# Products of constants in seven of TensorE's waits, and an earlier clear of an expert buffer, in a two-block transformer kernel

## The chip, the cores and the metric

The kernel runs on one core of one Trainium2 chip. The metric is the device time of one execution in microseconds; the median of three runs is compared. TensorE (PE in the profile), VectorE (DVE), ScalarE (ACT), GpSimd (POOL) and SyncE (SP) each run their own list of instructions in the order in which it is written and meet through semaphores.

## The reference

The input is 256 tokens by 1024 channels. The first block is modulated normalisation, a causal convolution beside latent attention, an output projection, and a mixture of 32 experts of which each token takes two. The second block has two layers, each of feed-forward, mixer, feed-forward and a gated embedding; the first mixer is a gated recurrent unit (RG-LRU), the second a causal pooling.

```python
x = first_block(x, c, positions, ...)     # conv + attention, then hier_moe
for i in range(DEPTH_2):                  # DEPTH_2 = 2
    h = h + 0.5 * swiglu(rms_norm_2(h, ffn1_norm[i]), ...)
    hn = rms_norm_2(h, mix_norm[i])
    m = rglru_mixer(hn, ...) if i % 2 == 0 else pool_mixer(hn, ...)
    h = h + m
    h = h + 0.5 * swiglu(rms_norm_2(h, ffn2_norm[i]), ...)
    gate = sigmoid(rms_norm_2(h, ple_norm[i]) @ ple_w_gate[i])
    h = h + gate * (p[i] @ ple_w_proj[i])
return rms_norm_2(h, final_norm)
```

## The kernel before

The order of all work is written out by hand, one function per engine. Channels lie on the 128 partitions and the 256 tokens on the free axis, in 8 chunks of 128 channels. A weight block of 128 x 2048 numbers arrives in one of four `raw` buffers (SyncE's queue), ScalarE copies its upper part into `w_hi` (L1187), VectorE computes the rest `w_lo` (L1637), and TensorE multiplies both; a split pair comes free when TensorE has used it (`w_used`), and splits run three blocks ahead (`ahead`, `splits`).

The places that matter here, in order of time:

- Routing. After the output projection TensorE forms router logits and the two sums of squares (`sums_of_chunks(mix, "x", 2)`, L562 and L564). VectorE then makes the per-token root (`token_roots`, L1651 to L1663), and a long chain of small steps that picks two experts. TensorE waits for `"chosen"` (L1959), forms five small rank products (L874 to L881), then `choose(0, k)` gathers tokens per expert (L893, 32 products with 64 columns), and `gate_up(0)` (L911) starts the experts. GpSimd clears `other_w`, a third expert buffer of 128 x 6144, (L2447) after it has seen those sums of squares, and later fills it by indirect DMA (L2455).
- The end of the experts. `down(15)` (L943), then ScalarE and VectorE make `block_hi` and `block_lo` (L1420, L2092), then `combine(15)` (L956) and the first feed-forward.
- The mixer `lru`. `two_column_products`, `sums_of_squares`, `column_product(("lru_in", 2), 2)`, `spread_root` (L570), then a wait for VectorE's copy of the spread root (L1679), then the products `lru_in` 3 to 9 and two groups of gate products (L1078).
- The scan. ScalarE and VectorE run `scan_half(0)` and `scan_half(1)`; TensorE's five `row_product(("lru_out", j), ...)` (L484 to L486) wait for `y_lo` of chunks 2j and 2j + 1, and from j = 3 on also for weight splits that stand behind both halves of the scan in ScalarE's and VectorE's order (four, then one more that waits for TensorE's `lru_out` 3). VectorE's `add_banks` (L2105) stands behind those.
- `ffn2_0`. TensorE's first two units (L511, L512) wait chunk by chunk for `h_lo` (L1684).
- `pool_mix`. After the sums of squares TensorE waits for `by_token` (L2375 on VectorE, L1603 on ScalarE), then forms the window products (L1149, L1152).

The feed-forward names its splits ahead as well; after units 0 and 1 of `ffn1_0` TensorE waits for the split of unit 2.

Of the kernel before, what the change touches and what calls it, by code (L numbers as in the profile page):

```python
# [67 lines left out]
PER_BUFFER = 3 * SLOT  # L68
# [112 lines left out]
def build(nc, a, consts, out):  # L181

    ctx = ExitStack()
    with ctx:
# [118 lines left out]
        def scratch(size):  # L303
            x = arena[:, spot[0]:spot[0] + size]
            spot[0] += size
            assert spot[0] <= ARENA
            return x
# [30 lines left out]
        pt = p_t.rearrange("p (b h t) -> p b h t", b=3, h=HEADS)  # L338

        spot[0] = 0  # L340
        chosen = [scratch(KD * SET).rearrange("p (k n) -> p k n", k=KD) for _ in range(2)]
        moe_c = scratch(M_END)
        gated_hot = [scratch(TT * SET).rearrange("p (t n) -> p t n", t=TT) for _ in range(2)]
        hidden_t = [scratch(2 * TURN).rearrange("p (k n) -> p k n", k=2) for _ in range(2)]
        hidden = [hid[:, n, 0:2 * P] for n in range(2)]
# [12 lines left out]
        route_c = var[:, 0:NR]  # L358
        TURN_BANK = (5, 7, 6, 0)
        index_f = scratch(TURNS)  # L360
        other_w = scratch(PER_BUFFER)
        with nc.sbuf_tensor("index_i", [P, TURNS], I32) as index_i:
            pass
        count, m_e, end_e, first_e = (x[:, 0, :] for x in (m_all, blk, end_all, place))
# [116 lines left out]
        def tensor_program(T_):  # L481
            def product3(dst, w, x, first, last, check=True):
                (wh, wl), (xh, xl) = w, x
                T_.matmul(dst, wh, xh, start=first, stop=False, skip_group_check=not check)  # L484
                T_.matmul(dst, wh, xl, start=False, stop=False, skip_group_check=not check)  # L485
                return T_.matmul(dst, wl, xh, start=False, stop=last, skip_group_check=not check)  # L486

            def await_split(i):
                T_.wait_ge(hi_made.sem, hi_made.at(i))
# [67 lines left out]
            def sums_of_chunks(st, key, b):  # L557
                T_.wait_ge(st.pool.sem, st.pool.at((key, KD - 2)))
                T_.wait_ge(st.act.sem, st.act.at((key, "sq", KD - 1)))
                sq = squares_of(st)  # L560
                for t in range(TT):
                    T_.matmul(bank[b][:, t:t + 1], sq[:, 0, t * P:(t + 1) * P], ones[:, 0:1],  # L562
                              start=True, stop=False)
                    last = T_.matmul(bank[b][:, t:t + 1], sq[:, KD - 1, t * P:(t + 1) * P],  # L564
                                     ones[:, 0:1], start=False, stop=True)
                last.then_inc(st.pe.sem, st.pe.up((key, "sum")))

            def spread_root(st, key, b, diagonals=tmp_a):
                T_.wait_ge(st.dve.sem, st.dve.at((key, "diag")))
                T_.matmul(pair(b)[:, 0, :], ones[:, :], diagonals, start=True, stop=True).then_inc(  # L570
                    st.pe.sem, st.pe.up((key, "spread")))
# [282 lines left out]
            for k in range(KD):  # L854
# [8 lines left out]
                for t in range(TT):  # L863
# [3 lines left out]
                    if k % 4 == 3:  # L867
                        last.then_inc(moe.pe.sem, moe.pe.up(("turned", n)))
            sums_of_chunks(mix, "x", 2)

            T_.wait_ge(moe_c_in.sem, 16)
# [59 lines left out]
            def down(p):  # L932
                T_.wait_ge(moe.act.sem, moe.act.at(("hidden_t", p)))
                if p:
                    T_.wait_ge(moe.dve.sem, moe.dve.at(("block_lo", p - 1)))
                for b in (2 * p, 2 * p + 1):
                    T_.wait_ge(expert_in[b % 4][2].sem, expert_in[b % 4][2].at(b))
                if p:
                    T_.wait_ge(other_in[1].sem, other_in[1].at(p))
                for half in range(2):  # L940
                    for k in range(2):
                        for n, (_, w) in enumerate(weights_of(p)):
                            last = T_.matmul(  # L943
                                bank[2 + half][n * SLOTS:(n + 1) * SLOTS, :],
                                hidden_t[p % 2][:, k, n * SLOTS:(n + 1) * SLOTS],
                                w[:, k, half * 512:(half + 1) * 512], start=k == 0, stop=k == 1,
                                skip_group_check=True)
                last.then_inc(moe.pe.sem, moe.pe.up(("down", p)))
# [22 lines left out]
            for p in range(TURNS):  # L971
                gate_up(p)
                turn_hot(p)
                if p:
                    combine(p - 1)
                turn_hidden(p)
                T_.wait_ge(moe.dve.sem, moe.dve.at(("slot_gate", p)))
                for k in chunks_of(p)[2:] + chunks_of(p)[0:2]:
                    if k == chunks_of(p)[0]:
                        T_.wait_ge(moe.act.sem, moe.act.at(("hidden_t", p)))  # L980
                    choose(set_of(p) + 1, k)
                down(p)
            combine(TURNS - 1)

            def feed_forward(name, turn=None):
# [100 lines left out]
            sums_of_squares(lru, "x", 3)  # L1086
            column_product(("lru_in", 2), 2)
            spread_root(lru, "x", 3)
            T_.wait_ge(lru.dve.sem, lru.dve.at(("x", "rstd")))
            column_product(("lru_in", 3), 3)  # L1090
            T_.wait_ge(lru.dve.sem, lru.dve.at(("evac", 0)))
# [15 lines left out]
            T_.wait_ge(lru.dve.sem, lru.dve.at(("evac", 6)))  # L1107
            column_product(("lru_in", 9), 2)
            T_.wait_ge(lru.act.sem, lru.act.at(("ig", KR - 1)))
            for j in range(KR // 2):  # L1110
                T_.wait_ge(lru.dve.sem, lru.dve.at(("y_lo", 2 * j + 1)))
                row_product(("lru_out", j), [a_hi[:, 2 * j + c, :] for c in range(2)],
                            [a_lo[:, 2 * j + c, :] for c in range(2)], j == 0, j == KR // 2 - 1,
                            lru.pe)

            feed_forward("ffn2_0", lambda: turn_p(0, ffn["ffn2_0"]))
            embedding(0)
            feed_forward("ffn1_1")
# [21 lines left out]
            T_.wait_ge(st.pool.sem, st.pool.at(("x", KD - 1)))  # L1140
            sums_of_squares(st, "x", 4)
            T_.wait_ge(means_in.sem, 16)
            for g in range(len(WINDOWS)):
                who = st.dve if g % 2 == 0 else st.act
                T_.wait_ge(who.sem, who.at(("by_token", g)))
                for m in range(2):
                    at = slice((2 * g + m) * P, (2 * g + m + 1) * P)
                    dst = pair(4 + g)[:, m, :]
                    T_.matmul(dst[:, 0:P + REACH], by_token[:, 0, at],  # L1149
                              means[:, g, 0:P + REACH], start=m == 0, stop=False,  # L1150
                              skip_group_check=True)
                    last = T_.matmul(dst[:, P:T], by_token[:, 1, at], means[:, g, P + REACH:],  # L1152
                                     start=False, stop=True, skip_group_check=True)
                last.then_inc(st.pe.sem, st.pe.up(("group", g)))
# [1248 lines left out]
        def gpsimd_program(G):  # L2403
# [38 lines left out]
                    mix.pool.sem, mix.pool.up(("scaled", c)))  # L2442
            G.wait_ge(attn.pe.sem, attn.pe.at(("y", HEADS // 2 - 1)))
            G.dma_start(moe_c, a["moe_constants"]).then_inc(moe_c_in.sem, moe_c_in.up("all", 16))
            add_squares(mix, KD - 1)
            G.wait_ge(mix.pe.sem, mix.pe.at(("x", "sum")))
            G.memset(other_w, 0.0).then_inc(moe.pool.sem, moe.pool.up("cleared"))  # L2447
            G.wait_ge(moe.dve.sem, moe.dve.at("index"))
            G.wait_ge(moe.pool.sem, moe.pool.at("cleared"))
            for p in range(1, TURNS):  # L2450
# [208 lines left out]
```

## Time and profile before

| | |
|---|---|
| median of three runs | 1565.97 us (1564.42 to 1570.62) |
| the profiled execution | 1569.87 us, its span 1568.2 us |
| mean granted TensorE clock | 0.937 |
| busy | PE 1406.2 us (90%), DVE 921.5, ACT 669.1, POOL 126.2 |
| DMA | 317.79 MB at a mean of 203 GB/s |

### The profile page before, as it was taken

The page shows a single profiled execution, that of the slowest core. Times are in us where ns is not written, and L with a number is a line of the kernel's source. Part 1 is how long each engine was busy: PE and PEld are TensorE (multiplying, and loading weights), DVE is VectorE, ACT ScalarE, POOL GpSimd, SP SyncE. Part 2 cuts the span into 40 slices and gives each one's busy share as a digit, 9 for nine tenths or more (in the row PEclk, how much of TensorE's full clock was granted, in tenths as well). Part 3 has the DMA queues.
Part 4 walks back from the last instruction along what each step waited for, and adds up shares of the span by engine and source line. Part 5 has one row for each costly group of instructions (what it writes and reads, how often), then busy time and mean ns, then how long its engine had stood idle before and what let it go on. Part 6 is the DMA issues. An engine that isn't in the chain of part 4 may idle for free.

```text
span 1568.2 us, 23295 instructions
## 1 busy us (share of the span) xinstructions
PE 1406.2 (90%) x9593; PEld 1129.0 (72%) x9593; DVE 921.5 (59%) x1482; ACT 669.1 (43%) x993; POOL 126.2 (8%) x142
## 2 busy tenths in 40 slices
PE   5797687899989899999893899999799998999995
PEld 2774447454545488889893888889688888888884
DVE  3514334522232378876865778865778767788663
ACT  2432252111111255555356455554555556455542
POOL 1001102011111010001000100000100004000001
PEclk8888778799999999999997899999899999999997
DMA  7341266599999645546620445555345554455520
GB/s 297 147 161 55 109 277 272 217 417 396 410 389 399 268 183 189 199 177 238 239 81 27 148 162 205 191 188 188 122 162 188 188 188 161 162 195 188 190 106 27
DMA packets 48749, 317.79 MB, mean 203 GB/s; under 512 B 9923, under 2 KB 9924, under 8 KB 11396
## 3 DMA queue, kind: packets, MB, share of 16 engines
q1 hardware_dynamic: 42464, 307.12, 51.8%
q0 software_dynamic: 4704, 4.58, 0.9%
q10 hardware_dynamic: 1476, 4.61, 0.8%
q8 instruction: 76, 1.25, 0.3%
q14 instruction: 29, 0.24, 0.0%
HBM read 359.26 MB, written 1.05 MB: 230 GB/s over the span
## 4 chain that ended last, share of the span: by engine, by line
PE 81%; DVE 6%; DMA 6%; ACT 4%; issue 2%; POOL 1%; ACTq 0%; POOLq 0%; DVEq 0%
PE psum L511 32%; PE psum L512 16%; PE psum L911 7%; DMA arena<-in_experts_gate_up,index_i 4%; PE psum L484 4%; PE psum L485 3%; PE psum L486 3%; PE psum L943 2%; DVE w_lo L1637 2%; PE psum L581 2%; PE psum L702 1%; PE psum L1078 1%; PE psum L893 1%; PE psum L956 1%; DMA raw<-in_stream 1%
## 5 line engine op out<-in xcount | busy, mean ns | idle before, releaser
L511 PE MATMUL psum<-a_both,w_hi 128*128 128x512 f32 x1408 | 503.5, 402 | 7.6 <-DVE a_both L1684 7.6
L1637 DVE TENSOR_TENSOR w_lo<-raw,w_hi 128x2048 fp32r<-128x2048 f32 x168 | 382.0, 2286 | 136.6 <-ACT w_hi L1187 136.6
L512 PE MATMUL psum<-a_both,w_lo 128*128 128x256 f32 x1408 | 397.4, 282 | 0.0
L1187 ACT ACTIVATE w_hi<-raw 128x2048 fp32r<-128x2048 f32 x168 | 317.0, 1901 | 49.6 <-PE psum L486 43.9
L511 PEld LDWEIGHTS psum<-a_both,w_hi 128*128 128x128 f32 x1408 | 267.2, 190 | 74.6 <-issue 9.1
L512 PEld LDWEIGHTS psum<-a_both,w_lo 128*128 128x128 f32 x1408 | 268.9, 191 | 0.1
L511 PE MATMUL psum<-h_all,w_hi 128*128 128x512 f32 x704 | 244.6, 392 | 0.0
L484 PE MATMUL psum<-a_both,w_hi 128*128 128x256 f32 (+1 forms) x560 | 166.0, 296 | 49.9 <-issue 20.8
L512 PE MATMUL psum<-h_all,w_lo 128*128 128x256 f32 x704 | 197.0, 280 | 0.0
L485 PE MATMUL psum<-a_both,w_hi 128*128 128x256 f32 (+1 forms) x560 | 163.8, 292 | 0.0
L486 PE MATMUL psum<-a_both,w_lo 128*128 128x256 f32 (+1 forms) x560 | 163.3, 292 | 0.0
L511 PEld LDWEIGHTS psum<-h_all,w_hi 128*128 128x128 f32 x704 | 132.2, 188 | 29.3
L484 PEld LDWEIGHTS psum<-a_both,w_hi 128*128 128x128 f32 (+1 forms) x560 | 112.2, 200 | 52.6 <-issue 34.7
L512 PEld LDWEIGHTS psum<-h_all,w_lo 128*128 128x128 f32 x704 | 132.3, 188 | 0.0
L2412 POOL TENSOR_TENSOR dense_squares<-dense_squares 128x256 f32<-128x256 f32 x63 | 51.6, 820 | 956.6 <-ACT dense_squares L1204 953.2
L911 PE MATMUL psum<-expert_w,arena 128*32 128x512 f32 x512 | 114.5, 599 | 13.2 <-DMA arena<-in_experts_gate_up,index_i 7.2
L1454 ACT ACTIVATE h_all<-hid 128x256 fp32r<-128x256 f32 x88 | 36.8, 418 | 194.2 <-DVE hid L2162 194.2
L485 PEld LDWEIGHTS psum<-a_both,w_hi 128*128 128x128 f32 (+1 forms) x560 | 112.4, 201 | 0.1
L486 PEld LDWEIGHTS psum<-a_both,w_lo 128*128 128x128 f32 (+1 forms) x560 | 112.1, 200 | 0.1
L911 PE MATMUL psum<-arena 128*32 128x512 f32 x240 | 106.1, 594 | 0.0
L911 PEld LDWEIGHTS psum<-expert_w,arena 128*32 128x32 f32 x512 | 34.5, 111 | 88.9 <-issue 72.3
L2138 DVE TENSOR_TENSOR hid<-psum,hid 128x512 f32<-128x512 f32 x88 | 60.9, 692 | 5.2
(347 smaller groups left out, 1688.8 us busy)
## 6 DMA issues: line engine op xcount, KB each, us to landing
raw<-in_stream SPq DMA_DIRECT2D x191, 1024.0 KB, 4.8
expert_w<-in_experts_gate_up SPq DMA_DIRECT2D x64, 1024.0 KB, 10.3
expert_w<-in_experts_down SPq DMA_DIRECT2D x32, 1024.0 KB, 11.9
arena<-in_bands ACTq DMA_DIRECT2D x1, 3840.0 KB, 13.8
expert_w<-in_taps SPq DMA_DIRECT2D x1, 2048.0 KB, 8.3
arena<-in_x SPq DMA_DIRECT2D x1, 1024.0 KB, 6.1
out<-arena SPq DMA_DIRECT2D x2, 512.0 KB, 2.6
raw<-in_stream SPq DMA_DIRECT2D x1, 768.0 KB, 6.0
```

The lines of the kernel that those rows point to most:

```text
L484: T_.matmul(dst, wh, xh, start=first, stop=False, skip_group_check=not check)
L485: T_.matmul(dst, wh, xl, start=False, stop=False, skip_group_check=not check)
L486: return T_.matmul(dst, wl, xh, start=False, stop=last, skip_group_check=not check)
L511: T_.matmul(bank[b][:, :], wh, x, start=first, stop=False, skip_group_check=True)
L512: return T_.matmul(bank[b][:, 0:T], wl, x[:, 0:T], start=False, stop=last, skip_group_check=True)
L581: last = T_.matmul(bank[b][32 * n:32 * n + 32, :], c_act[:, k:k + 1].to_broadcast([P, 32]), w[:, n, :], start=half == 0, stop=half == 1, s ...
L911: last = T_.matmul(bank[0][n * SLOTS:(n + 1) * SLOTS, :], chosen[g % 2][:, k, at], w[:, k, :], start=k == 0, stop=k == KD - 1, skip_group_ ...
L1187: S.activation(w_hi[n % N_SPLIT][:, 0:size], raw[i % N_RAW][:, 0:size], ACT.Copy).then_inc(hi_made.sem, hi_made.up(i))
L1454: S.activation(h_all[:, u, 0:T], h[:, 0, :], ACT.Copy).then_inc(st.act.sem, st.act.up(("hid_hi", u)))
L1637: V.tensor_tensor(w_lo[n][:, 0:size], raw[i % N_RAW][:, 0:size], w_hi[n][:, 0:size].bitcast(F32), ALU.subtract).then_inc(lo_made.sem, lo_m ...
L2138: V.tensor_tensor(h, psum[:, b:b + 2, 0:T], h, ALU.add).then_inc(d.sem, d.up(("added", u)))
L2412: G.tensor_tensor(sq[:, 0, :], sq[:, 0, :], sq[:, k, :], ALU.add).then_inc(st.pool.sem, st.pool.up((key, k)))
```

## The change

Two parts. (a) A helper `hold_clock(n, b)` issues n products of `ones` (128 x 128) with the first 512 columns of the constants `cst` into a PSUM bank b that nobody reads then; it waits for nothing and signals nothing. It is called seven times: 10, 4, 4, 20, 4, 3 and 5 products. (b) On GpSimd the clear of `other_w` stands ahead of the mixer's sums of squares, right behind the issue of the DMA of `moe_constants`, and no longer waits for TensorE; for that, `other_w` and `moe_c` have moved to the start of the shared `arena`, a region whose last reader GpSimd has already waited for.

```diff
         spot[0] = 0
+        other_w = scratch(PER_BUFFER)
+        moe_c = scratch(M_END)
         chosen = [scratch(KD * SET).rearrange("p (k n) -> p k n", k=KD) for _ in range(2)]
-        moe_c = scratch(M_END)
...
         index_f = scratch(TURNS)
-        other_w = scratch(PER_BUFFER)
...
+            def hold_clock(n, b):
+                for _ in range(n):
+                    T_.matmul(bank[b][:, :], ones[:, :], cst[:, 0:512], start=True, stop=True,
+                              skip_group_check=True)
...
             sums_of_chunks(mix, "x", 2)
+            hold_clock(10, 4)
             T_.wait_ge(moe_c_in.sem, 16)
...
                 down(p)
+            hold_clock(4, 0)
             combine(TURNS - 1)
...
             spread_root(lru, "x", 3)
+            hold_clock(4, 4)
             T_.wait_ge(lru.dve.sem, lru.dve.at(("x", "rstd")))
...
             T_.wait_ge(lru.act.sem, lru.act.at(("ig", KR - 1)))
+            hold_clock(20, 3)
             for j in range(KR // 2):
+                if j == 2:
+                    hold_clock(4, 3)
                 T_.wait_ge(lru.dve.sem, lru.dve.at(("y_lo", 2 * j + 1)))
...
+            hold_clock(3, 0)
             feed_forward("ffn2_0", lambda: turn_p(0, ffn["ffn2_0"]))
...
             T_.wait_ge(means_in.sem, 16)
+            hold_clock(5, 7)
             for g in range(len(WINDOWS)):
...
             G.dma_start(moe_c, a["moe_constants"]).then_inc(moe_c_in.sem, moe_c_in.up("all", 16))
+            G.memset(other_w, 0.0).then_inc(moe.pool.sem, moe.pool.up("cleared"))
             add_squares(mix, KD - 1)
-            G.wait_ge(mix.pe.sem, mix.pe.at(("x", "sum")))
-            G.memset(other_w, 0.0).then_inc(moe.pool.sem, moe.pool.up("cleared"))
             G.wait_ge(moe.dve.sem, moe.dve.at("index"))
```

TensorE's order at the routing, before (the sums of squares, the rank products, the gather):

```order
L562 MATMUL psum<-ones,arena 128x1
L564 MATMUL psum<-ones,arena 128x1
L874 MATMUL psum<-arena 128x32
L875 MATMUL psum<-arena,ones 128x32
L877 MATMUL psum<-arena 128x32
L879 MATMUL psum<-arena,ones 128x32
L881 MATMUL psum<-arena,ones 128x32
L893 MATMUL psum<-one_hot,a_both 128x64 x32
```

And in the changed kernel, whose line numbers are 6 to 7 higher here:

```order
L568 MATMUL psum<-ones,arena 128x1
L570 MATMUL psum<-ones,arena 128x1
L491 MATMUL psum<-cst,ones 128x512 x10
L881 MATMUL psum<-arena 128x32
L882 MATMUL psum<-arena,ones 128x32
L884 MATMUL psum<-arena 128x32
L886 MATMUL psum<-arena,ones 128x32
L888 MATMUL psum<-arena,ones 128x32
L900 MATMUL psum<-one_hot,a_both 128x64 x32
```

Ten products with 512 columns now stand between the sums and the rank products; the other six calls stand in the same way directly ahead of the instruction that waits.

GpSimd's order around the clear, before (its `TENSOR_TENSOR arena<-arena` are the sums of squares of the mixer):

```order
L2441 TENSOR_TENSOR hid<-hid,stat 128x256 x4
L2444 DMA arena<-in_moe_constants 128x657
L2412 TENSOR_TENSOR arena<-arena 128x256 x6
L2447 MEMSET arena 128x6144
L2455 DMA arena<-in_experts_gate_up,index_i 128x4096
```

And in the changed kernel:

```order
L2455 TENSOR_TENSOR hid<-hid,stat 128x256 x4
L2458 DMA arena<-in_moe_constants 128x657
L2459 MEMSET arena 128x6144
L2426 TENSOR_TENSOR arena<-arena 128x256 x6
L2468 DMA arena<-in_experts_gate_up,index_i 128x4096
```

The clear has moved past the six sums. The lists of VectorE, ScalarE and SyncE hold the same instructions in the same order.

## Rows read from the trace of the kernel before

**Rows 1.** The page: granted clock in tenths, in 40 equal slices of the span.

```profile
PEclk8888778799999999999997899999899999999997
```

**Rows 2.** Chain that ended last, by engine.

```profile
PE 81%; DVE 6%; DMA 6%; ACT 4%; issue 2%; POOL 1%; ACTq 0%; POOLq 0%; DVEq 0%
```

**Rows 3.** Timeline of PE: first instruction after each wait, with idle time before it.

```profile
278.33 0.60 PE L874 MATMUL psum<-arena 128*128 128x32 f32 x2 [13.36 <-DVE arena L1959]
...
545.94 0.56 PE L956 MATMUL psum<-a_both,h_hi 96*128 96x256 f32 x1 [4.05 <-DVE h_lo L2092]
...
760.28 0.40 PE L484 MATMUL psum<-a_both,w_hi 128*128 128x256 f32 x1 [4.04 <-DVE stat L1679]
...
845.60 0.55 PE L484 MATMUL psum<-a_both,w_hi 128*128 128x256 f32 x1 [20.81 <-issue]
...
863.13 0.58 PE L484 MATMUL psum<-a_both,w_hi 128*128 128x256 f32 x1 [4.17 <-DVE a_both L1684]
...
873.03 0.43 PE L484 MATMUL psum<-a_both,w_hi 128*128 128x256 f32 x1 [2.48 <-DVE w_lo L1637]
...
888.81 0.47 PE L511 MATMUL psum<-a_both,w_hi 128*128 128x512 f32 x1 [2.54 <-DVE a_both L1684]
...
1320.32 0.58 PE L1149 MATMUL psum<-arena 128*128 128x144 f32 x1 [4.89 <-DVE arena L2375]
```

**Rows 4.** Stretches: length, busy PE, PEld, DVE, ACT, POOL; clock, DMA share, GB/s.

```profile
281.90:292.40 10.50, 9.69 (x40) 7.68 (x42) 3.87 (x18) 2.32 (x5) 0.00 (x0) 0.50 0.00 1
300.00:540.00 240.00, 226.94 (x1643) 113.63 (x1645) 65.85 (x185) 42.93 (x95) 27.57 (x28) 1.00 0.96 384
545.90:552.30 6.40, 6.36 (x25) 6.00 (x26) 4.95 (x13) 2.90 (x8) 1.55 (x2) 0.50 1.02 429
760.60:763.90 3.30, 3.30 (x18) 3.30 (x17) 3.12 (x7) 0.00 (x0) 0.00 (x0) 0.50 1.02 415
779.20:790.20 11.00, 11.00 (x55) 9.70 (x53) 8.09 (x14) 7.87 (x11) 0.00 (x0) 1.00 0.27 97
873.60:876.50 2.90, 2.90 (x16) 2.90 (x15) 2.90 (x2) 2.35 (x2) 0.00 (x0) 0.50 0.84 282
890.30:893.60 3.30, 3.30 (x13) 2.82 (x12) 3.30 (x7) 2.17 (x6) 2.87 (x4) 0.50 0.00 0
1320.40:1323.70 3.30, 3.30 (x15) 3.30 (x16) 1.71 (x5) 1.14 (x4) 2.69 (x3) 0.50 0.61 253
```

**Rows 5.** Timeline of DVE and POOL around the clear's old and new place.

```profile
265.83 0.16 DVE L1658 TENSOR_TENSOR vec<-vec 128x2 f32<-128x2 f32 x1
266.02 4.25 DVE L1660 TENSOR_SCALAR vec<-vec 128x2 f32<-128x2 f32 x1
...
265.03 5.22 POOL L2447 MEMSET arena<- 128x6144 f32 x1 [4.03 <-PE psum L564]
...
217.07 0.71 POOL L2444 DMA_DIRECT2D arena<-in_moe_constants  x1
249.30 0.73 POOL L2412 TENSOR_TENSOR arena<-arena 128x256 f32<-128x256 f32 x1 [31.52 <-ACT arena L1204]
...
230.43 0.19 DVE L1690 TENSOR_TENSOR mod<-psum,vec 128x32 f32<-128x32 f32 x1 [16.17 <-PE psum L590]
```

**Rows 6.** The chain that ended last, in order of time: start, duration, what.

```profile
282.09 7.04 PE psum L893 x32
289.74 8.61 PE psum L911 x32
...
779.32 11.22 PE psum L1078 x52
```

**Rows 7.** Timeline of DVE (splits after the scan; of units 2 and 3) and of PE.

```profile
870.59 8.90 DVE L1637 TENSOR_TENSOR w_lo<-raw,w_hi 128x2048 fp32r<-128x2048 f32 x4 [1.38 <-ACT w_hi L1187]
...
558.55 4.49 DVE L1637 TENSOR_TENSOR w_lo<-raw,w_hi 128x2048 fp32r<-128x2048 f32 x2 [1.38 <-ACT w_hi L1187]
...
561.89 0.50 PE L551 MATMUL psum<-ones,dense_squares 128*128 128x1 f32 x4
```

## The prediction

> **What bounds the kernel now.** I read the page first: TensorE is busy for 90% of the span (the table above), and its row of the granted clock has notches [rows 1]. The chain that ended last is 81% TensorE, 6% VectorE, 6% DMA [rows 2]. So the end is set by TensorE, except in a few waits and in the experts, where the DMA engines are 96% busy from 300 to 540 [rows 4]. Next I listed TensorE's own waits: the eight of over 2 us that this change touches [rows 3]. A row's start less its idle time is the start of the wait. Last I asked for the clock behind them. After each wait TensorE works for 3 to 10 us at 0.50 of its clock, 1.2 GHz, before it is back at 2.4 [rows 4]. Thus a wait costs twice: its length, and half of the slow stretch behind it, where the end hangs on TensorE's products.
>
> **The price of one product of constants.** No row shows this product. The nearest is the gate product L1078, also f32 with 128 x 128 weights: 52 records with 256 columns fill 11.22 us [rows 6], 0.216 us each at full clock. 512 columns are twice that, and two records make a product: 0.86 us. At half clock it is 1.71 us. During those 11 us of f32 products the clock is 1.00 from 779.20 on [rows 4], which is my reason to expect that these hold it.
>
> **The clear.** VectorE's L1660 works on 128 x 2 numbers and takes 4.25 us; its neighbour L1658, as small, takes 0.16 [rows 5]. GpSimd's clear ends at 270.25, L1660 at 270.27. So the clear holds VectorE up, and the rank products of TensorE end a wait of 13.36 us for VectorE's chain behind it. Saved: 4.25 - 0.16 = 4.1 us; ScalarE, which works between these steps, I take to keep up. In the new place the clear follows the DMA issue at 217.07 and ends near 223. GpSimd has no work until 249.30 and VectorE none from 214.26 to 230.43 [rows 5]: that is the cover. Without it the price would be up to 4.1 us again. Nobody on GpSimd is late for it, since its indirect DMAs wait for VectorE's index anyway. The Trainium skill ("SBUF — State Buffer", Who interferes with whom) says that a VectorE operation in a 2-port mode and a GpSimd one shut each other out whole, while one with two inputs in SBUF is disturbed only by a GpSimd operation that reads. By that rule, the trace agrees: the two-input L1658 passes under the clear and L1660 is shut out.
>
> Is the 4.1 us kept? The rank products come at 274.2 in place of 278.33, `choose` at 278.0 in place of 282.09, `gate_up(0)` at 285.6 in place of 289.74 [rows 3, 6]. The DMA engines stand still from 281.9 to 292.4 [rows 4] and start again on what these bring, so the stage with full DMA moves as a whole. I count 4.1, with up to 0.9 off: the slow stretch now ends some 3 us into `gate_up(0)`, and may by chance end later.
>
> **The seven calls**: start of the wait, end of the products, moment at which the work can go on.
>
> 1. Ten at the routing: 264.97 + 8.6 = 273.6, against 274.2. They fit. But then only five small rank products and gaps of 0.6 and 2.7 us come before `choose`. In the trace, waits of 2.48 and 2.54 us already cost the clock at 873 and 890 [rows 3, 4]. So I expect it to fall here, and `choose`, which did not bring it back although TensorE was busy for 9.69 of 10.50 us [rows 4], to run slow as now. The rank products gain 1 us, but VectorE's own chain ends later than they do. Worth 0.
> 2. Four before `combine(15)`: 541.89 + 3.4 = 545.3, against 545.94. The stretch to 552.3 is slow [rows 4]: 6.4 us of work at half clock, 3.2 at full. Not all counts: the sums behind units 0 and 1 come at 561.89 now, unit 2 right after, but its `w_lo` is ready only at 558.55 + 2.25 = 560.8 [rows 7]. That chain on VectorE starts 0.5 us earlier, as the first products of `combine` are faster, so 560.3. From about 562.2 to 560.4: 1.8 us.
> 3. Four after `spread_root`: 756.2 + 3.4 = 759.6, against 760.28. The slow stretch to 763.9 is 3.4 us long [rows 4]: 1.7 us. Behind it TensorE has hardly a gap until the scan, so it counts: 1.7.
> 4. Twenty before the scan: 824.79 + 17.2 = 842.0, against 845.60. The 3.6 us that are left are longer than the waits that lose the clock now. And what TensorE gains in j = 0 and 1 it spends waiting for `y_lo` of j = 2, 4.17 us now [rows 3]. Worth 0.
> 5. Four before j = 2: 858.96 + 3.4 = 862.4, against 863.13. j = 2 may gain 1.6 us, but j = 3 waits for a split that stands on VectorE from 870.59 on [rows 7], and starts at 873.03 all the same. That wait grows from 2.48 to 4.1 us, and j = 3 starts slow, as now [rows 4]. Worth 0, down to a loss of 0.6.
> 6. Three before `ffn2_0`: 886.27 + 2.6 = 888.85, against 888.81. It fits by a hair. Slow stretch 890.3 to 893.6, and 11 us of products in the two units outlast VectorE's chunks: 1.7.
> 7. Five in `pool_mix`: 1315.43 + 4.3 = 1319.7, against 1320.32. Slow from 1320.32 to 1323.7: 1.7, of which I take 1.6.
>
> **Sum.** 4.1 + 0 + 1.8 + 1.7 + 0 + 0 + 1.7 + 1.6 = 10.9 us, off the profiled execution's own 1569.87: 1559.0. That execution lies 3.9 us above the median of the runs shown; I take the same 10.9 off the median: 1565.97 - 10.9 = 1555.1, say **1555**. The runs differ by 6 us among themselves, and where the clock falls after a gap is not tied to the program. So each clock term can be worth from half of a slow stretch of 3.4 us (1.7) to half of one of 6.4 (3.2), or 0.9 where other work covers it; four such terms make 5 to 9, the clear 3.2 to 4.1, call 5 down to -0.6. The likeliest case alone gives 1552 to 1559.
>
> **Rivals.**
>
> - *Only the clear counts.* The products fill the waits, but the gaps left over lose the clock all the same. For it: each call leaves 0.6 to 0.7 us, and 2.5 us sufficed to lose it. Against: 0.7 is little beside 2.5. 1565.97 - 4.1 = 1562. Chance 0.12.
> - *The clock also holds through the routing.* Then `choose` (7.04 us) and the first 3.2 us of `gate_up(0)` [rows 6] run at full clock: 3.5 + 1.6 = 5.1 us more, 1550. Against it stand the waits of 2.5 us. The Trainium skill ("TensorE: Matmul & The Clock Gate", Why this matters for your kernels) asks only that longer idle gaps between bursts be avoided, which by itself would let gaps of 0.6 and 2.7 us pass and so give this rival. The trace does not agree: 2.48 and 2.54 us cost it the clock. Chance 0.10.
> - *Given back in the experts.* The clear's 4.1 us are lost because a load there waits for something that does not move with the routing. Against it: the idle DMA engines before 292.4. 1565.97 - 6.8 = 1559. Chance 0.10.
> - *Slower.* Products of constants do not count as work, and the clock falls beneath them. The place is the scan: all twenty at 1.71 us end at 859.0, 13.4 us late; j = 0 and 1 and four more (6.8 us) follow, j = 2 comes some 16 us late, and the wait before j = 3 swallows 2.5: 13. The ten end at 282.1, 7.9 us late, which eats the clear's gain. 1565.97 + 13 = 1579. It decides as soon as more than four of the twenty run at half clock. Against it: 1.00 under L1078. Chance 0.06.
> - The likeliest, 1555: 0.62.
>
> **The numbers.** What a measurement of this kernel can tell from no change is about 0.5%, 7.8 us: below 1558.1 is faster, above 1573.8 slower. The likeliest case lies below 1558.1 for 0.57 of its 0.62; with 0.10 for the clock held throughout that is 0.67. Within: 0.05 + 0.12 + 0.10 = 0.27. Slower: 0.06. The range takes in 1562 above and 1550 below, 1549.5 to 1562.5; outside stay the slow case and the edges.
>
> **What would show it.** L1660 at 0.16 us, the rank products near 274, `gate_up(0)` near 285.6; the clear near 218 and no small VectorE operation of several us beside it. Fifty products of 0.86 us, clock 1.00 beneath them, and 1.00 where it is 0.50 at 546, 761, 890 and 1321 (less the shift by then). Still 0.50 under `choose` and at the start of j = 3. TensorE's waits under 1 us at four of the places, and some 4 us before j = 3. The prediction is wrong if the clock shows 0.50 under the products, if it stays 1.00 under `choose`, or if a split, such as that of unit 2 in `ffn1_0`, or a DMA takes up what TensorE gives.

## The result: 0.46% faster, and above the range

Medians of twenty runs of each kernel on one chip: before 1572.22 us (1564.42 to 1576.16), changed 1563.95 us (1555.17 to 1572.9), ratio 0.9954, 95% interval 0.9935 to 0.9974. In the first experiments both were timed again: 1568.66 us (33 runs) and 1561.37 us (10 runs), ratio 0.9945, interval 0.9918 to 0.9972. So the change is worth 7 to 9 us, about 0.5%. The forecast was 10.9 us less, 1555.0 us, with a range up to 1562.5 us; the changed kernel's median lies 1.5 us above it.

The profiled execution took 1560.99 us, its span 1559.4 us, with a mean granted clock of 0.957 (before: 1568.2 and 0.937). The page of the changed kernel, answering to [rows 1] and [rows 2]:

```profile
PEclk8888869899999999999999999999899999999997
```

```profile
PE 78%; DMA 8%; DVE 6%; ACT 4%; issue 2%; POOL 1%; ACTq 0%; POOLq 0%; DVEq 0%; SPq 0%
```

The 7 and the 8 at the scan (slices 22 and 23, 823 to 902 us before) have become 9s. Left are the head up to 234 us, the routing, the 8 between 1092 and 1131 us, at `embedding(0)` and `ffn1_1`, and the 7 of the tail; but for the routing, nothing was filled there. TensorE's first instruction after each filled wait, with the idle time that is left; [rows 3] has the same places before. Ahead of `ffn2_0` no idle time is left, so it has no line:

```profile
269.38 0.38 PE L881 MATMUL psum<-arena 128*128 128x32 f32 x2 [0.60 <-DVE arena L1973]
273.15 1.06 PE L900 MATMUL psum<-one_hot,a_both 128*128 128x64 f32 x4 [2.49 <-DVE one_hot L2012]
...
543.29 0.35 PE L963 MATMUL psum<-a_both,h_hi 96*128 96x256 f32 x1 [0.42 <-DVE h_lo L2106]
...
755.96 0.39 PE L484 MATMUL psum<-a_both,w_hi 128*128 128x256 f32 x1 [0.60 <-DVE stat L1693]
...
839.73 0.39 PE L484 MATMUL psum<-a_both,w_hi 128*128 128x256 f32 x1 [3.60 <-DVE a_both L1698]
...
857.31 0.39 PE L484 MATMUL psum<-a_both,w_hi 128*128 128x256 f32 x1 [0.87 <-DVE a_both L1698]
...
867.21 0.55 PE L484 MATMUL psum<-a_both,w_hi 128*128 128x256 f32 x1 [3.88 <-DVE w_lo L1651]
...
1313.18 0.51 PE L1163 MATMUL psum<-arena 128*128 128x144 f32 x2 [0.40 <-DVE arena L2389]
```

Stretches of the changed kernel (columns as in [rows 4]): under the twenty products, behind calls 2, 3, 6 and 7, and three places where the clock is still lost (`choose`, j = 0 and j = 3 of the scan):

```profile
818.90:836.10 17.20, 17.20 (x41) 7.33 (x39) 6.98 (x12) 12.00 (x22) 0.00 (x0) 1.00 0.18 62
543.30:549.60 6.30, 5.56 (x35) 4.97 (x36) 5.38 (x15) 3.41 (x10) 2.40 (x3) 1.00 1.01 423
756.00:759.40 3.40, 3.40 (x28) 3.40 (x29) 3.22 (x7) 0.00 (x0) 0.00 (x0) 1.00 1.02 417
883.70:887.00 3.30, 3.30 (x19) 2.93 (x20) 3.30 (x7) 2.09 (x7) 2.87 (x4) 1.00 0.06 22
1313.20:1316.50 3.30, 3.30 (x28) 3.30 (x29) 2.72 (x8) 2.05 (x6) 3.10 (x5) 1.00 0.65 268
273.20:280.20 7.00, 6.98 (x32) 6.84 (x32) 0.77 (x4) 2.19 (x5) 0.00 (x0) 0.50 0.15 62
842.00:844.30 2.30, 2.30 (x13) 2.30 (x12) 2.12 (x5) 1.20 (x2) 0.00 (x0) 0.50 0.00 0
866.00:872.00 6.00, 4.79 (x22) 4.83 (x23) 6.00 (x4) 4.14 (x3) 0.00 (x0) 0.50 0.63 231
```

The clock is 1.00 under the products and behind calls 2, 3, 6 and 7. The twenty are 17.3 us long, 0.87 us each as priced. The clear and VectorE's small step, in the timeline of POOL and DVE (before: [rows 5]):

```profile
210.03 5.24 POOL L2459 MEMSET arena<- 128x6144 f32 x1
```

```profile
260.95 0.16 DVE L1672 TENSOR_TENSOR vec<-vec 128x2 f32<-128x2 f32 x1
261.14 0.17 DVE L1674 TENSOR_SCALAR vec<-vec 128x2 f32<-128x2 f32 x1
```

The step went from 4.25 to 0.17 us. So most of the mechanisms came out as drawn, and the time didn't. Two profiles alone don't say why: the changed kernel reaches the sums at the routing 4.9 us earlier (259.7 against 264.6), where nothing was changed, and takes 6.3 us longer from `gate_up(0)` to `combine(15)` (262.5 against 256.2). What is chance in that?

### The profile page after: what moved, and what is told of

Its sections match the earlier page's. It is cut to its first block, busy times and chain, and to the rows that moved or that the text cites. A ratio compares the mean times of both kernels' runs of the same rounds, so it can differ in the third digit from the quotient of the medians.

```text
span 1559.4 us, 23493 instructions
## 1 busy us (share of the span) xinstructions
PE 1437.6 (92%) x9693; PEld 1133.1 (73%) x9693; DVE 917.2 (59%) x1482; ACT 668.9 (43%) x993; POOL 126.7 (8%) x142
## 4 chain that ended last, share of the span: by engine, by line
PE 78%; DMA 8%; DVE 6%; ACT 4%; issue 2%; POOL 1%; ACTq 0%; POOLq 0%; DVEq 0%; SPq 0%
PE psum L517 32%; PE psum L518 16%; PE psum L918 7%; DMA arena<-in_experts_gate_up,index_i 6%; PE psum L484 4%; PE psum L485 4%; PE psum L486 4%; DMA raw<-in_stream 2%; DVE w_lo L1651 2%; PE psum L708 1%; PE psum L1086 1%; PE psum L900 1%; ACT w_hi L1201 1%; PE psum L587 1%; PE psum L950 1%
## 6 DMA issues: line engine op xcount, KB each, us to landing
arena<-in_bands ACTq DMA_DIRECT2D x1, 3840.0 KB, 13.4
```

## Experiments

Three theories stood ahead. Theory 1: each part is worth what was forecast, and the head and the experts differ by chance. Theory 2, the rival: the experts give the clear's gain back, through the buffers' new places or the earlier start. Theory 3: the calls are worth less than forecast.

**The parts apart.** `clear_only` is the changed kernel without the calls; `holds_only` is the kernel before with them:

```diff
-            hold_clock(10, 4)
...
-            hold_clock(4, 0)
...
```

and so on for all seven; and `holds_only`, in which both buffers stand where they were before too:

```diff
-            G.memset(other_w, 0.0).then_inc(moe.pool.sem, moe.pool.up("cleared"))
             add_squares(mix, KD - 1)
+            G.wait_ge(mix.pe.sem, mix.pe.at(("x", "sum")))
+            G.memset(other_w, 0.0).then_inc(moe.pool.sem, moe.pool.up("cleared"))
```

> The changed kernel without its seven calls of hold_clock: only the earlier clear of other_w and the new places of other_w and moe_c. Theory 1 (each part is worth about what was forecast, and the experts' stage between gate_up(0) and combine(15) differs by chance between executions): the small VectorE step at 0.17 us, choose 4 us sooner after the sums, ratio about 0.997 (4 us off). Theory 2 (the clear's gain is given back in the experts, because the load there does not start sooner or runs slower with the buffers in their new places): ratio 1.000, and the stretch from the end of gate_up(0) to combine(15) again near 253 us, where the kernel before had 247.6.

> The kernel before with the seven calls of hold_clock alone; the clear and the buffers in their old places. Theory 1: 6 to 7 us off, ratio 0.9955 to 0.9965, no gain at the routing, clock 1.00 behind calls 2, 3, 6 and 7. Theory 2: the same 6 to 7 us, which is then the whole gain of the change, and the stretch from gate_up(0) to combine(15) back near 247.6 us. Theory 3 (the calls are worth less than forecast, since a waiting VectorE takes up what TensorE gains): ratio 0.998 or more.

> The changed kernel once more, for its ratio on the same chip as its parts, and a second profile. Theory 1: ratio 0.993 (10.9 us off), the stretch from gate_up(0) to combine(15) anywhere from 247 to 254 us. Theory 2: ratio 0.9955, that stretch again near 253 us. Theory 3: ratio 0.9955 to 0.997, with that stretch near 248.

> The kernel before against itself. Every theory expects a ratio of 1.000 with an interval of some 0.2% to either side. Its second profile shows what varies by chance: theory 1 expects the head (up to the sums at the routing, 264.97 us before) and the stretch from gate_up(0) to combine(15) (247.6 us) to move by several us against the first profile; theory 2 expects the second of them to stay within 1 us.

Measured on one chip: `clear_only` 1568.5 us, ratio 0.9989 (0.9965 to 1.0013); `holds_only` 1567.62 us, 0.9987 (0.9964 to 1.001); `after_again` 0.9945 (0.9918 to 0.9972); `before_again` 1571.8 us, 1.0007 (0.998 to 1.0035). An interval of a part is about 4 us to either side, as large as the part. These ratios separate the theories poorly. That of `holds_only` speaks for theory 3: its interval barely reaches the 0.9955 to 0.9965 of theory 1. By their ratios the two parts make 3.8 us together and the whole makes 8.6; the intervals leave room for that. The stages of the profiles say more. A third profile of the kernel before was taken later:

> The kernel before against itself, for a third profile of it. If its first profile was one with more lost clock than is usual: the stretch from combine(15) to the end again 1013 to 1015 us in place of 1018.96, the stretch from j = 3 to ffn2_0 14.3 us in place of 15.8. If the first profile was the usual one: near 1019 us.

It gave 1572.25 us, ratio 1.0002 (0.9983 to 1.0021), and a profile much like the first one from `combine(15)` on.

The table gives stretches in us, each the difference of two starts in TensorE's timeline; the last row runs to the end of its last product. The expectations count the experts from the end of `gate_up(0)` (247.6 us in the first profile), the table from its start (256.2). "With calls" are `holds_only`, the changed kernel, `after_again` and, behind the experts, `fill_choose` (below); "without calls" are the three profiles of before and `clear_only`.

| stretch | without calls | with calls | difference of the means | forecast |
|---|---|---|---|---|
| start to the sums at the routing | 264.6, 264.3, 263.1, 264.2 | 263.3, 259.7, 263.6, 267.2 | -0.6 | 0 |
| the sums to `choose` | old clear: 17.48 (three), 17.48 (`holds_only`) | early clear: 13.42 (three), 13.43 | -4.1 (the clear) | -4.1 |
| `choose` to `gate_up(0)` | 7.65 (four) | 7.65 (three of them) | 0.0 | 0 |
| `gate_up(0)` to `combine(15)` | old clear: 256.2, 261.2, 260.9, 263.4 (`holds_only`) | early clear: 259.7 (`clear_only`), 262.5, 260.0, 264.9 (`no_five`), 259.4 (`fill_j3`) | +0.9 | 0 |
| `combine(15)` to `lru_in` 3 | 214.34, 213.87, 213.75, 212.27 | 211.84, 212.67, 212.45, 212.44 | -1.2 | -1.8 |
| `lru_in` 3 to the scan | 85.32, 85.17, 85.19, 85.09 | 83.77 (three), 83.76 | -1.4 | -1.7 |
| scan, j = 0 to j = 3 | 27.43, 27.43, 27.42, 27.45 | 27.48 (three), 27.47 | 0.0 | 0 |
| j = 3 to `ffn2_0` | 15.78, 14.29, 15.70, 14.29 | 15.77, 16.41, 15.77, 16.53 | **+1.1** | 0 to +0.6 |
| `ffn2_0` to the wait behind `spread_root` in `embedding(0)` | 218.86, 217.34, 219.05, 217.55 | 217.35, 217.45, 217.57, 217.67 | -0.7 | -1.7 |
| `ffn1_1` to `pool_mix`'s windows | 199.64, 199.26, 199.40, 199.23 | 199.05, 199.09, 199.08, 199.17 | -0.3 | 0 |
| windows to the last sums | 232.87, 231.83, 232.76, 234.19 | 231.15, 231.15, 231.04, 230.52 | -1.9 | -1.6 |
| `combine(15)` to the end, in all | 1018.96, 1013.91, 1018.00, 1014.44 | 1011.14, 1012.75, 1011.89, 1011.94 | **-4.4** | **-6.8** |

What follows. Up to `choose`, the early clear gains 4.1 us with the calls or without; `clear_only` and `holds_only` differ by it in the step itself, and the line of `holds_only` in DVE's timeline is long again:

```profile
264.71 4.24 DVE L1674 TENSOR_SCALAR vec<-vec 128x2 f32<-128x2 f32 x1
```

These profiles neither show theory 2 nor exclude it: the means of the experts' stage differ by 0.9 us (261.3 with the early clear, 260.4 with the old one), while profiles of one and the same kernel differ by up to 5. The first profile of before, at 256.2, was the shortest of all. From 300 to 540 us the DMA engines are nearly always busy; the changed kernel, then `before_again` (the share and GB/s are the last two numbers):

```profile
300.00:540.00 240.00, 222.70 (x1598) 108.22 (x1593) 66.91 (x182) 42.89 (x91) 27.68 (x28) 0.99 0.93 369
```

```profile
300.00:540.00 240.00, 224.33 (x1611) 110.98 (x1610) 64.74 (x181) 40.43 (x91) 27.69 (x28) 0.99 0.96 384
```

369 and 384 GB/s. But before had 384 too, and its stage was 5.0 us shorter than that of `before_again`, so the rate alone doesn't explain the spread; what does stays open. The time of `lean` (below) speaks against theory 2. Theory 3 holds for the rest: the calls give 4.4 us, not 6.8.

**Where the calls lose.** In the kernel before, j = 3 is sometimes at full clock and sometimes not. In its first and third profile the slow stretch in j = 2 lasted some 3 us, the wait ahead of j = 3 was 2.48 and 2.63 us, and the clock was lost again. In `before_again` (and `clear_only`) most of j = 2 ran at half clock, the wait was 1.16 us (1.21), and the clock held; it held through the wait of 2.55 us ahead of `ffn2_0` as well. The timeline and the stretches behind both:

```profile
877.07 0.36 PE L484 MATMUL psum<-a_both,w_hi 128*128 128x256 f32 x1 [1.16 <-DVE w_lo L1637]
891.36 0.47 PE L511 MATMUL psum<-a_both,w_hi 128*128 128x512 f32 x1 [2.55 <-DVE a_both L1684]
```

```profile
877.10:882.00 4.90, 4.90 (x41) 4.90 (x42) 4.90 (x3) 2.91 (x2) 0.00 (x0) 1.00 0.80 289
891.40:894.70 3.30, 3.30 (x19) 2.91 (x20) 3.30 (x7) 2.09 (x7) 2.87 (x4) 1.00 0.27 114
```

In the changed kernel the wait is 3.88 us in every profile, the clock was lost between 2 us ahead of the start of j = 3 and 1 us behind it in all four profiles with calls of the table, and the stretch behind is never below 15.77. Two kernels ask whether call 5 did that. `no_five` leaves it out; `fill_j3` adds four products before j = 3:

```diff
-                if j == 2:
-                    hold_clock(4, 3)
```

```diff
-                if j == 2:
+                if j == 2 or j == 3:
                     hold_clock(4, 3)
```

> The changed kernel without call 5 (the four products before j = 2 of the scan). Theory A (call 5 is a loss: it makes j = 2 fast, so that TensorE comes sooner to a wait for a split that does not move, the wait before j = 3 grows to 3.88 us and the clock is lost for j = 3): the wait before j = 3 is 1 to 2.5 us, the clock stays at 1.00 under j = 3 in most executions, and the stretch from the start of j = 2 to that of ffn2_0 is 24.2 us in place of 25.7 to 26.3; 1.5 to 2 us off the changed kernel. Theory B (call 5 is worth nothing either way): that stretch stays at 25.7 us or more.

> The changed kernel with four more products before j = 3 of the scan, in the wait of 3.88 us. Theory A: the wait left is about 0.4 us, j = 3 and the split behind it come at full clock, and the stretch from the start of j = 2 to that of ffn2_0 is 23.5 to 24.2 us, some 2 us off the changed kernel. Theory B (that stretch is set by VectorE's and ScalarE's splits): it stays near 25.7 us.

Measured on one chip: `no_five` 1562.6 us, ratio 0.9932 (0.9908 to 0.9955); `fill_j3` 1560.19 us, 0.9924 (0.9901 to 0.9947). From j = 3 to `ffn2_0` 14.30 and 14.29 us, in place of 15.77 to 16.53. First `no_five`, its timeline of PE and the stretches behind both starts, then `fill_j3` from j = 3 on:

```profile
865.27 0.58 PE L484 MATMUL psum<-a_both,w_hi 128*128 128x256 f32 x1 [4.49 <-DVE a_both L1696]
875.17 0.36 PE L484 MATMUL psum<-a_both,w_hi 128*128 128x256 f32 x1 [1.31 <-DVE w_lo L1649]
```

```profile
865.30:871.30 6.00, 6.00 (x28) 6.00 (x29) 5.64 (x13) 1.69 (x5) 0.00 (x0) 0.51 0.01 3
875.20:880.20 5.00, 5.00 (x42) 5.00 (x43) 5.00 (x3) 2.91 (x2) 0.00 (x0) 1.00 0.78 298
```

```profile
868.10:882.30 14.20, 14.20 (x102) 12.47 (x103) 12.41 (x16) 6.21 (x8) 0.13 (x1) 1.00 0.91 329
```

Theory A holds in its numbers: j = 2 at half clock takes up the time that TensorE would wait anyway, j = 3 starts at the same distance (9.90 us) in every kernel, and call 5 only turned a wait of 1.3 us into one of 3.88 that costs the clock. Either cure gives 1.5 to 2.2 us in this stretch. (The ratios agree, but their intervals reach over that of the changed kernel.)

**The wait before `choose`.**

```diff
                       stop=True).then_inc(moe.pe.sem, moe.pe.up("rank"))
+            hold_clock(2, 4)
```

> The changed kernel with two more products between the rank products and choose, in the wait of 2.49 us. Theory A (a wait of 2.5 us costs the clock, products of constants hold it): choose takes 3.5 us in place of 7.04, gate_up(0) about 7.4 in place of 9.2, so gate_up(0) ends 5 us sooner after the sums of the routing; the experts behind it move along, about 5 us off the changed kernel (ratio to the kernel before 0.9915). Theory B (choose with its 64 columns loses the clock by itself): choose still takes 6 to 7 us. Theory C (the stage behind is bound by the DMA queues and takes the gain back): choose is fast, and the stretch from the start of gate_up(0) to combine(15) grows by what was won, beyond the 259.7 to 263.4 us of the profiles so far.

Measured: 1562.09 us, ratio 0.992 (0.9894 to 0.9946). PE's timeline:

```profile
280.64 3.76 PE L901 MATMUL psum<-one_hot,a_both 128*128 128x64 f32 x32 [0.69 <-DVE one_hot L2013]
285.02 8.76 PE L919 MATMUL psum<-expert_w,arena 128*32 128x512 f32 x32 [0.62 <-issue]
295.29 0.34 PE L936 MATMUL psum<-cst,hid 64*128 64x64 f32 x2 [1.17 <-DVE hid L2092]
```

`choose` takes 3.76 us in place of 7.04, so the lost clock there came from the wait of 2.49 us (theory A), and theory B, by which it still takes 6 to 7, falls. `more` and `lean` (below) have the same two products, and 3.76 us too. `gate_up(0)`, though, hardly gains: 8.76 us against the 8.61 of [rows 6] and 9.1 in the changed kernel; the clock is lost behind `choose` instead (285.4 to 288.8 us here, and within 0.3 us of the start of `gate_up(0)` in `more` and `lean`). No run shows why it falls there; in `narrow` (below) products with 64 columns in a row held it, so it isn't the 64 columns alone. The first product on `hid` comes 28.07 us after the sums in place of 31.80 in `after_again`: 3.7 us of the 5 expected. Theory C has no support: from `gate_up(0)` to `combine(15)` 262.1 us, in `more` and `lean` 262.5 and 261.8, all inside the spread. Even under `choose` the cure is not certain: in `head` (below), with the same two products and the same waits of 0.70 us and less, the clock fell 2 us into `choose`, which took 5.17 us. Its stretches:

```profile
273.50:275.10 1.60, 1.56 (x14) 1.56 (x15) 0.36 (x2) 0.44 (x2) 0.00 (x0) 1.00 0.76 307
276.00:282.00 6.00, 5.38 (x21) 3.35 (x23) 2.94 (x14) 1.80 (x3) 0.00 (x0) 0.50 0.00 1
```

**More places filled.** `more` takes both and fills three more waits, in banks that VectorE has read by then:

```diff
                 column_product((name, "gate", 3), 3)
+                T_.wait_ge(st.dve.sem, st.dve.at(("gate", 1)))
+                hold_clock(6 if layer == 0 else 9, 0)
...
             sums_of_squares(st, "x", 0)
+            hold_clock(2, 1)
             spread_root(st, "x", 0)
+            hold_clock(4, 1)
```

> The changed kernel with five more places filled: two products before choose, four before j = 3, six before ffn1_1 (wait of 5.66 us), nine before the last sums of squares (8.38 us), two and four in the two waits behind them (2.00 and 3.81 us). If products of constants hold the clock wherever the wait left is under 1 us: 5 us at the routing, 2 us in the scan, 1.7 us behind ffn1_1, and at the end 1.8 us under the transposes and about 1 us in the small products ahead of them: 11 us off the changed kernel, ratio to the kernel before 0.988. If only the places that TensorE alone decides count (ffn1_1 and the end): 4.5 us, ratio 0.992.

Measured: **1555.53 us** where before had 1573.23 on that chip, ratio **0.9888** (0.9866 to 0.991), which excludes the 0.992 of the second case. The stages show some 9.9 of the 11 us expected: 3.7 from the sums at the routing to the first product on `hid` (28.07 us again), and 6.2 behind. `combine(15)` to the end takes 1005.67 us, 6.2 less than the mean of those with the seven calls: 1.8 from j = 3 to `ffn2_0`, 1.5 from `ffn1_1` to `pool_mix` (197.57), 0.3 in the windows and their followers, and 2.6 in the tail. The tail's timeline; before, the sums took 1.02 us, the spread 1.22 and the transposes 3.67:

```profile
1540.45 0.61 PE L557 MATMUL psum<-ones,dense_squares 128*128 128x1 f32 x4 [0.69 <-POOL dense_squares L2431]
1540.91 1.96 PE L491 MATMUL psum<-cst,ones 128*128 128x512 f32 x4
1543.05 0.70 PE L576 MATMUL psum<-stat,ones 128*128 128x256 f32 x2 [0.18 <-DVE stat L1687]
1543.59 3.60 PE L491 MATMUL psum<-cst,ones 128*128 128x512 f32 x8
1547.56 1.97 PE L1188 MATMUL psum<-cst,normed 128*128 128x128 f32 x16 [0.37 <-DVE normed L2417]
```

`lean` drops what was judged worthless from it: calls 4 and 5, and three of the four products before j = 3.

> The kernel called more without call 4 (twenty before the scan) and call 5 (four before j = 2), and with one product in place of four before j = 3. If calls 4 and 5 are worth nothing, since j = 2 waits for VectorE anyway and a slow j = 2 only shortens the wait before j = 3: the same time as more, ratio 0.989, the stretches from the scan's first product to j = 2 (17.5 us) and from j = 3 to ffn2_0 (14.3 us) unchanged. If they hold a clock that is lost otherwise: 1 to 3 us longer than more.

Measured: **1553.4 us**, ratio **0.9878** (0.9856 to 0.99), as `more` within the interval: 27 products fewer, and no loss that the times can tell (the two were timed on different chips, each against before). In its profile the scan from j = 0 to j = 3 takes 27.43 us; from j = 3 to `ffn2_0` it took 15.34, so the 14.3 us expected were missed by 1 us. The clock was 1.00 there; the time is a wait of 1.02 us ahead of `ffn2_0`. ScalarE's split behind `lru_out` 3 came that much later, since it waited for a load; in `more` TensorE's products released it. ScalarE in `more`, then in `lean`:

```profile
873.62 1.92 ACT L1206 ACTIVATE w_hi<-raw 128x2048 fp32r<-128x2048 f32 x1 [3.15 <-PE psum L486]
```

```profile
870.55 1.91 ACT L1205 ACTIVATE w_hi<-raw 128x2048 fp32r<-128x2048 f32 x1 [4.20 <-DMA raw<-in_stream]
```

These starts are 6.09 and 7.14 us behind those of j = 3. Whether the load was late by chance or through the calls left out, one profile doesn't say.

`lean` also bears on theory 2. Outside the head and the experts its stages are 16.8 us shorter than before: 4.1 up to `choose`, 3.3 from there to `gate_up(0)`, and 9.4 from `combine(15)` on (1016.3 in the mean without calls, 1006.9 here). Its median is 17.6 us below that of before, with an interval of 15.7 to 22.6. Had the experts given back the clear's 4.1 us, 12.7 would be left, outside of this interval. That takes the head, where nothing was changed, as equal in the mean, and the stages from few profiles; a small part given back stays possible.

**The head.** `head` fills three waits there on top of `more`. Its products overwrite bank 7, in which the sums of the modulation (at 162 and 176 us) are still unread (VectorE reads them at 226), so that the router works on other numbers and its experts are others.

```diff
+            hold_clock(11, 5)
             two_column_products("cq", "val01", 1, 5, wait_h)
...
             def turn_probabilities(t):
+                hold_clock((8, 5)[t], 7)
```

> The kernel called more, with three waits of the head filled too: eleven products before cq (wait of 10.23 us at 50), eight and five before the two turns of the probabilities (7.89 us at 158, 5.65 us at 190). In the profiles so far TensorE works at half clock for 5 to 9 us behind each of them. If the same rule holds: 2.5 us behind each, of which the two in the attention may be covered by VectorE's and ScalarE's chains: 2.5 to 7 us off the stretch up to the sums at the routing, which took 259.7 to 267.2 us in the profiles so far. If the head is set by the chains of VectorE and ScalarE and by the loads: no change there.

Measured: 1573.5 us, ratio 1.0004 (0.9986 to 1.0022). This says nothing of the filled waits: the stretch from `gate_up(0)` to `combine(15)` took 280.3 us, and these are other experts' loads and products. Up to the sums at the routing it took 260.1 us, inside the 259.7 to 267.2 of the others. The head's own gain stays open.

**Small products.** `narrow` asks what sort of product holds the clock, which was the hinge of the rival that forecast slower:

```diff
-                for _ in range(n):
-                    T_.matmul(bank[b][:, :], ones[:, :], cst[:, 0:512], start=True, stop=True,
+                for _ in range(8 * n):
+                    T_.matmul(bank[b][:, 0:64], ones[:, :], cst[:, 0:64], start=True, stop=True,
```

> The changed kernel with eight products of 64 columns in the place of each one of 512, so that TensorE is busy for the same time with the same number of columns. Theory A (it counts that TensorE is busy): as the changed kernel, ratio 0.995. Theory B (small products do not hold or bring back the clock, as choose with its 64 columns did not bring it back): the clock falls beneath them and they take twice as long; the twenty before the scan end some 13 us late, the others 3 us late, and the kernel comes out slower than before, ratio 1.005 to 1.015. This is the mechanism of the rival that forecast slower.

Measured: 1593.14 us, ratio 1.0127 (1.0103 to 1.0152). The ratio is that of theory B, but its reason is not: the clock is at 1.00 from 760 to 935 us (stretch, columns as in [rows 4]):

```profile
760.00:935.00 175.00, 174.30 (x1341) 168.32 (x1340) 110.75 (x184) 82.22 (x123) 7.06 (x8) 1.00 0.29 103
```

Call 3 by itself, grouped by form (busy us, mean ns), then its first weight loads in the timeline:

```profile
L491 PEld LDWEIGHTS psum<-cst,ones 128*128 128x128 f32 x64 | 7.3, 192 | 0.1
L491 PE MATMUL psum<-cst,ones 128*128 128x64 f32 x63 | 7.1, 274 | 0.0
```

```profile
764.33 3.76 PEld L491 LDWEIGHTS psum<-cst,ones 128*128 128x128 f32 x32
```

Each record brings a weight load, and 64 of these fill 7.3 us, 0.11 us apiece, while 64 columns at the rate of the 512-column records (0.43 us each) would need 0.43 / 8 = 0.054 us. So the load of 128 columns of weights sets the pace; with 512 columns it is shorter than the product. The Trainium skill ("TensorE: Matmul & The Clock Gate", LDWEIGHTS (loading the stationary operand)) puts a load at its number of columns divided by 1.2 in ns, for 128 columns an estimate of 0.107 us; the trace agrees, with 0.11. Both theories were wrong in one half: small products hold the clock, yet they aren't as long as eight to one. So all fillers came out about twice as long as forecast, and the run shows the price of a filler that is too long: the ten delayed `choose` to 20.4 us after the sums (13.4 with the 512-column ones), call 3 ended 2.9 us late (7.1 us in place of 4.2 to the next product), and the twenty took 36 us.

## Why the prediction was off

**The anchor.** The largest part of the miss lies in no stage of the kernel. 1555 was 10.9 us off the median of the three runs shown, 1565.97. In 20 runs, those three among them, and in 33, 11 and 23 others the kernel before had medians of 1572.22, 1568.66, 1573.23 and 1571.0 us. The miss of 8.9 us (1563.95 - 1555.05) is 6.25 us of that (1572.22 - 1565.97) and 2.6 us of effect (10.9 - 8.3, the difference of the two medians). The step that failed is "I take the same 10.9 off the median": three runs that span 6 us carry a median that is itself uncertain by some us, and the profiled execution's own 1569.87 stood nearer to what the kernel takes. The range was built from the terms and the rivals, all counted from that one median, and gave its error nothing: counted from 1569.87, the forecast would have been 1559.0.

**The clear.** Right, to 0.1 us, in its cause and its size: 17.48 to 13.42 us from the sums to `choose`. That rests on the step's own row, 4.25 and 4.24 us with the old clear, 0.17 with the early one. By the Trainium skill ("SBUF — State Buffer", Who interferes with whom) a two-input VectorE operation is disturbed only by a GpSimd one that reads: under the old clear L1658 took 0.16 us [rows 5], as its like do with no clear beside them, so the trace agrees. That it is kept through the experts is shown less sharply: their stage differs by 0.9 us within a spread of 5 or more, and the median of `lean` speaks against 4.1 us given back.

**Call 1.** Worth 0, as forecast: 17.48 us to `choose` and 7.66 behind it in `holds_only`, the same as before. With both parts in, the clock fell in the wait of 2.49 us ahead of `choose` (at 271.3 us), and `choose` ran slow, as drawn. No run tells what the two products of `fill_choose` are worth without the ten. The rule that would have let gaps of this length pass ("TensorE: Matmul & The Clock Gate", Why this matters for your kernels, in the Trainium skill) was set aside on the strength of two waits of 2.5 us. Here `fill_choose` bears that out at this place; but 2.55 us ahead of `ffn2_0` cost nothing in `before_again`. So a wait of this length costs the clock in some profiles and not in others, and no run shows what decides it.

**Calls 2 and 3.** Forecast 1.8 and 1.7 us, found 1.2 and 1.4. The term of call 2 was read from the profile with the longest slow stretch, 6.4 us behind the start of `combine(15)`; in the two others of before it was 5.3 and in `clear_only` 3.6. From that start to the sums behind units 0 and 1 it is 15.95, 15.47, 15.46 and 14.58 us without the calls and 14.05 to 14.27 with them. So the 1.8 us are there against the first profile, and 1.3 in the mean. Unit 2 follows these sums without a wait, so `w_lo` was no bound. (`clear_only` is as fast as those with the calls in the whole stretch, 212.27 us: the rest of it varies too.) Call 3 was read from the same profile, which lost most there as well: 85.32 us, against 85.09 to 85.19 in the others.

**Call 4.** Worth 0, as forecast, in all profiles, and `lean` lost nothing by leaving it out.

**Call 5.** The mechanism was right and the size too small. The wait before j = 3 grew, to 3.88 us against the 4.1 forecast, and j = 3 started slow. But "as now" was wrong: without the calls it starts slow in two profiles of four only. The loss is 1.1 us in the mean, about 1.8 against a kernel in which the clock holds, where 0 to 0.6 was given.

**Call 6.** The products fitted by a hair as forecast (883.62, with no idle time), and the clock held. Forecast 1.7 us, found 0.7, for the same reason: in two profiles of four the clock held at this place without them.

**Call 7.** Forecast 1.6, found 1.9. Here the wait of 4.89 us cost the clock in all four profiles, and so did the one of 4.04 us at call 3.

In sum: forecast 10.9, found by stages 4.1 + 4.4 = 8.5 (head and experts, -0.6 and +0.9, left out as inside their spread), by the medians 8.3. The step of the working that failed in size is that each slow stretch of the one profile was priced as if it stood in every execution. Behind waits of 4 us and more it was there in all four, at calls 2, 3 and 7, though not always as long; behind those of 1.2 to 2.6 us ahead of j = 3 and `ffn2_0` it was there in two of four, and the term of call 6 is worth half.

## What to carry to other kernels

Price a wait twice, by its length and by the slow products behind it, but weigh the second part by how often several profiles of the same kernel show it. Fill a wait only if the work behind it isn't followed by another wait that then grows: here one call lost 1 to 2 us by making j = 2 fast, and filling the next wait as well, or neither, gave it back. Take the level of the kernel before from many runs, for an error there goes whole into the forecast.

## What the runs showed of the hardware

- Products of constants hold the clock at 1.00, with 512 columns (17.3 us without other work) and with 64 columns. They can't be made shorter at will: with 128 columns of weights, a record of 64 columns still took 0.11 us (`narrow`).
- The clock can be lost with little idle time: in `head` it fell under `choose`, behind waits of 0.60 and 0.70 us, and in `narrow` too (at 290.5 us), behind one of 1.07. It can be kept over 2.55 us (`before_again`, `clear_only`).
- Profiles of one kernel, with nothing changed, differ by 5 us in the stage in which the DMA engines are busy for 0.96 of the time (256.2 to 261.2 us).
- A slow stretch ahead of a wait can be free, and shortens the wait: with j = 2 at half clock for some 6 us the next wait was 1.16 to 1.31 us (`before_again`, `clear_only`, `no_five`), and the clock held in each; with 3 us of it the wait was 2.48 and 2.63 us, and it was lost.
